# Gate products between the last recurrent job's links, and a border that TensorE does not wait at

**Trace summary.** How to read it: one execution, slowest core, us unless ns; L and a number is a source line. 1 busy time by engine, 2 the same in 40 slices (tenths; PEclk the granted TensorE clock), 3 DMA queues, 4 the chain that set the end, 5 groups by cost and what they waited for, 6 DMA issues and landing times.

```text
span 2082.3 us, 41400 instructions
## 1 busy us (share of the span) xinstructions
PE 1983.6 (95%) x18427; PEld 1756.8 (84%) x18427; DVE 1110.5 (53%) x2028; ACT 687.3 (33%) x1226; POOL 139.7 (7%) x134
## 2 busy tenths in 40 slices
PE   5998999999999999989999789999999999999997
PEld 2785444999999999989996578888858999999997
DVE  3235744575555552254645477687646655556223
ACT  3223545343333241132336422423113333334111
POOL 2000000000000000000005322222000000000000
PEclk9999999999999999999999799999999999999999
DMA  9024738122122223232210000000112221222322
GB/s 350 29 82 154 264 121 301 61 82 81 58 65 82 69 56 84 56 98 62 82 51 24 6 3 3 4 3 4 41 49 81 82 73 55 77 82 56 84 57 79
DMA packets 141522, 163.94 MB, mean 79 GB/s; under 512 B 2368, under 2 KB 106864, under 8 KB 141344
## 3 DMA queue, kind: packets, MB, share of 16 engines
q1 hardware_dynamic: 137872, 148.81, 22.1%
q0 software_dynamic: 3472, 12.48, 1.7%
HBM read 157.52 MB, written 3.75 MB: 77 GB/s over the span
## 4 chain that ended last, share of the span: by engine, by line
PE 87%; DVE 7%; DMA 3%; ACT 2%; issue 1%; POOL 0%; DVEq 0%; SPq 0%; ACTq 0%
PE ps L221 84%; DMA ring<-in_ada_w 2%; DVE work L2456 1%; PE ps L1222 1%; DVE work L493 1%; DVE small L1357 0%; PE ps L2236 0%; ACT work L1972 0%; PE ps L457 0%; PE ps L2218 0%; DVE x_lo_r L499 0%; DVE work L2011 0%; ACT work L1286 0%; PE ps L2225 0%; DVE work L2503 0%
## 5 line engine op out<-in xcount | busy, mean ns | idle before, releaser
L221 PE MATMUL ps<-x_hi_r,w_lo 128*128 128x320 f32 (+3 forms) x2240 | 522.2, 308 | 4.3 <-ACTq L205 3.3
L221 PE MATMUL ps<-x_lo_r,w_hi 128*128 128x320 f32 (+2 forms) x1792 | 425.8, 308 | 8.2 <-DVE g_lo L842 8.2
L221 PE MATMUL ps<-x_hi_r,w_hi 128*128 128x320 f32 (+2 forms) x1792 | 429.0, 311 | 0.9 <-issue 0.9
L221 PEld LDWEIGHTS ps<-x_hi_r,w_lo 128*128 128x128 f32 (+1 forms) x2240 | 374.4, 187 | 6.4 <-ACTq L205 3.5
L221 PE MATMUL ps<-work 64*64 64x64 f32 (+7 forms) x4762 | 330.2, 265 | 21.9 <-ACT work L1286 6.4
L221 PEld LDWEIGHTS ps<-work 64*64 64x64 f32 (+3 forms) x4762 | 219.7, 147 | 112.5 <-issue 69.3
L221 PEld LDWEIGHTS ps<-x_lo_r,w_hi 128*128 128x128 f32 x1792 | 306.6, 189 | 8.8 <-DVE g_lo L842 8.7
L221 PEld LDWEIGHTS ps<-x_hi_r,w_hi 128*128 128x128 f32 x1792 | 303.8, 188 | 1.4 <-issue 1.3
L673 DVE SCALAR_TENSOR_TENSOR work<-ps,par,work 128x511 f32<-128x511 f32 (+1 forms) x188 | 103.3, 549 | 262.7 <-ACT work L807 255.2
L721 DVE TENSOR_TENSOR w_lo<-ring,w_hi 128x1024 fp32r<-128x1024 f32 (+1 forms) x152 | 158.5, 1077 | 92.3 <-ACT w_hi L710 92.0
L710 ACT ACTIVATE w_hi<-ring 128x1024 fp32r<-128x1024 f32 (+1 forms) x152 | 135.6, 937 | 212.1 <-DMA ring<-in_ffn_down 184.8
(11 more groups left out here) (366 smaller groups left out, 2445.0 us busy)
## 6 DMA issues: line engine op xcount, KB each, us to landing
ring<-in_ada_w SPq DMA_DIRECT2D x24, 2048.0 KB, 8.1
ring<-in_ffn_up SPq DMA_DIRECT2D x44, 1024.0 KB, 7.2
ring<-in_ffn_down SPq DMA_DIRECT2D x16, 1408.0 KB, 7.0
ring<-in_l_w_in SPq DMA_DIRECT2D x11, 1024.0 KB, 5.2
ring<-in_l_w_out SPq DMA_DIRECT2D x4, 2048.0 KB, 8.2
ring<-in_l_w_in SPq DMA_DIRECT2D x3, 2048.0 KB, 10.2
h<-in_xT POOLq DMA_DIRECT2D x1, 2560.0 KB, 14.8
out_yT<-work POOLq DMA_DIRECT2D x2, 768.0 KB, 4.6
```

The costliest lines, as they stand in the source:

```text
L221: return pe.matmul(out, lhsT, rhs, start=first, stop=last)
```

**Starting point.**

| what | value |
| --- | --- |
| median of the runs | 2084.7 us |
| profiled execution, its own time | 2084.09 us |
| its span | 2082.3 us |
| TensorE busy | 95% of the span |
| last `ye` evacuated by VectorE | 1502.62 us |
| first mean starts behind the border | 1502.72 us |
| the weight load of the projection is issued | 1502.70 us |
| the projection's first units get their last gated tile, and TensorE goes on | 1541.04 us |

**Computes.**

```python
zc = zc + p['mu'] * (centred_shift(zc) - zc)
r, k, v, wd, ad, gd = jnp.split(zc, [...], axis=-1)
g = jax.nn.sigmoid(gd) @ p['g2']
...
def wkv_direction(i):
    ...
    return wkv_scan(r, jnp.exp(hsplit(logw)), kk, a, k_i, v, wkv0[i], reverse=(i == 1))
y_f, S_f = wkv_direction(0)
y_b, S_b = wkv_direction(1)
y = head_layernorm(y_f + y_b, p['ln_w'].reshape(HC, NC), p['ln_b'].reshape(HC, NC), WKV_LN_EPS)
y = y + jnp.sum(r * k * p['r_k'], axis=-1, keepdims=True) * v
oc = y.reshape(b, L, HC * NC) * g
...
merged = jnp.concatenate([oc, od], axis=-1)
return merged @ p['w_out'], (S_f, S_b, H_f, H_b)
```

**Change tried.** Eight pieces "gate" (half a gate product each, 320 columns, into PSUM banks 0 to 3) join the last job's order: five between its links, three behind the last link. `yi` stands between the first links instead of ahead of them. ScalarE copies each gate out there. After the recurrence TensorE drains and counts up but does not wait; its means wait for the data that they need. The weight loads wait for the last `yi` product in place of the border. VectorE makes each bonus product inside the loop over tiles in place of all four ahead of it.

```diff
+        def pass_phase(eng, who):
+            phase_no[who] += 1
+            eng.drain().then_inc(phase, 1)
...
         def wkv_last(n):
             return [("uw", n, q) for q in range(3)] + [("phi", n, q) for q in range(3)] + \
-                [("start", n, 0), ("z", n, 0), ("z", n, 1)] + \
-                [("yi", n, 0), ("yi", n, 1)] + [("chain", n, i) for i in range(9)] + [("ye", n, 0), ("ye", n, 1)]
+                [("start", n, 0), ("z", n, 0), ("z", n, 1), ("chain", n, 0), ("yi", n, 0), ("chain", n, 1), ("chain", n, 2),
+                 ("yi", n, 1), ("chain", n, 3)] + \
+                [piece for i in range(4, 9) for piece in (("gate", n, i - 4), ("chain", n, i))] + \
+                [("gate", n, 5), ("gate", n, 6), ("gate", n, 7), ("ye", n, 0), ("ye", n, 1)]
...
+                elif kind == "gate":
+                    g, (a, b) = i // 2, HALF[i % 2]
+                    if g >= 2:
+                        pe.wait_ge(sg("gate_read"), g - 1)
+                    ins = mm(pe, spair(g % 2, a, b), g2s[:, P * g:P * g + P], low(2, a, b))
+                    if i % 2 == 1:
+                        ins.then_inc(sg("gates"), 1)
...
+                elif kind == "gate" and i % 2 == 1:
+                    act.wait_ge(sg("gates"), i // 2 + 1)
+                    act.activation(gates_b[i // 2][:, :], spair(i // 2 % 2), ACT.Copy).then_inc(sg("gate_read"), 1)
...
-        MEAN_PAIR = (2, 3, 0, 1)
+        MEAN_PAIR = (0, 1, 2, 0)
...
             def mean(j):
+                if j < 2:
+                    pe.wait_ge(sg("gate_read"), 3 + j)
+                else:
+                    pe.wait_ge(*evacuated("ye", JOBS - 1, 0))
+                    pe.wait_ge(*evacuated("ye", JOBS - 1, 1))
+                if j == 3:
+                    pe.wait_ge(sg("y_centred"), 1)
...
-            def gates(j):
...
             for j in range(4):
-                gates(j)
                 sums(j)
                 unit(j % 2, ((4, 5), (4, 5), (0,), (1,))[j])
                 turn(j)
                 bonus(j)
...
         def post_act(act):
             for j in range(4):
-                act.wait_ge(sg("gates"), j + 1)
-                act.activation(gates_b[j][:, :], pair_ap(2), ACT.Copy).then_inc(sg("gate_read"), 1)
                 if j < 3:
                     square(j + 1)
...
         def post_dve(dve, ch):
-            for j in range(4):
-                dve.scalar_tensor_tensor(bonus_b[j][:, :], r_(j), pc("r_k", j), k_(j), ALU.mult, ALU.mult)\
-                    .then_inc(sg("rk_ready"), 1)
             for j in range(4):
                 dve.wait_ge(sg("st_root"), st0[j] + 1)
                 ch(dve.reciprocal(root(st0[j], 2), root(st0[j], 2)))
                 spread(dve, st0[j], st0[j] % 2, 2).then_inc(sg("st_rep"), 1)
+                dve.scalar_tensor_tensor(bonus_b[j][:, :], r_(j), pc("r_k", j), k_(j), ALU.mult, ALU.mult)\
+                    .then_inc(sg("rk_ready"), 1)
                 dve.wait_ge(sg("st_turned"), st0[j] + 1)
...
             wkv_pe(pe)
-            leave_phase(pe, PE_)
+            pass_phase(pe, PE_)
             begun = post_pe(pe)
...
                 if n == first_after_wkv:
-                    sp.wait_ge(phase, 4 * WKV_LEFT)
+                    sp.wait_ge(sg("wkv_yi"), 2 * JOBS)
```

More of the change, by code:

```diff
@@ L2607, in mean, with bonus @@
                 ins.then_inc(sg("y_mean"), 1)
-            def gates(j):
+            def bonus(j):
+                pe.wait_ge(sg("rk_ready"), j + 1)
                 if j == 0:
-                    pe.wait_ge(sg("y_centred"), 1)
+                    pe.wait_ge(sg("y_centred"), 3)
                 else:
                     pe.wait_ge(sg("bonus_read"), j)
[L2614 to L2620, removed]
                 for a, b in SEG:
@@ L2625, in sums @@
             def sums(j):
-                if j == 0:
-                    pe.wait_ge(sg("y_centred"), 2)
                 pe.wait_ge(sg("st_used"), st0[j])
@@ L2637, in unit @@
                 if 4 in ks:
-                    pe.wait_ge(sg("y_centred"), 3 + u)
+                    pe.wait_ge(sg("y_centred"), 4)
                     if u == 0:
@@ L2874, in _ @@
             pool.wait_ge(sg("stored"), 16 * outs[0])
-        WKV_LEFT = 4
         first_after_wkv = max(n for n, b in enumerate(blocks) if b[0] == "win") + 1
```

**Effect.** The edit hardly moved the run time (-0.38%).

The changed kernel takes 2074.2 us (median of five runs, 2072.59 to 2081.21) against 2084.37 us before in the same comparison; the ratio of the means is 0.9962, with a 95% interval of 0.9947 to 0.9976: some 8 us faster, 5 to 11 by the interval (the medians lie 10.2 us apart). The profiled execution was the slowest of the five, 2081.21 us with a span of 2079.4 us, and since TensorE's granted clock also drops elsewhere, at places that shift from run to run (0.97 against 1.00 from 104 to 300 us, 1.00 against 0.98 from 2000 to 2074 us, before against after), its span tells less of the change than the stretch that the change touches.

The account below looks back on a forecast made before the run. The prediction took TensorE to bound the stretch, mostly waiting around the last job's links, then at half clock. Its terms, 4.3 + 2 + 3.5 + 0.5 + 0.5 - 2 = 8.8 us saved, gave 2076.0 us, range 2073.0 to 2080.5.

Parts of the forecast that it names:

- Gate products taken off the path, 4.3 us: After the border: four gate products of 1.08 us each leave TensorE's path, saving 4.3 us.
- The clock kept, 3.5 us: Means and `ye`: the half clock's cost, 2.6 and 0.9 us, goes if TensorE stays busy enough for full clock.
- Pieces between links cost little, the last three about 1.2 us: Last job's links: 0.53 us pieces in 0.36 us gaps cost little; three behind the final link cost about 1.2 us net.
- The earlier start of the links, 0.5 us: `yi` products and their additions move between the first links, so links begin 0.5 to 1 us earlier; counted as 0.5.
- The weights arrive earlier, but that gives nothing of its own: Weight load issued earlier: no gain of its own, because the load was not waited for before.
- Bonus products, about 2 us: VectorE's four bonus products, 3.18 us on the chain, move into the loop; about 2 us should stay gone.
- The loss at the end, 0.8 us: End of the loop: VectorE's longer loop makes the first two units wait for the last gated tile, perhaps 0.8 us.
- The border's wait, 0.5 us: At the border after the recurrence: TensorE's wait leaves the path, saving 0.5 us.

**Why the time came out as forecast, and where the steps failed.**

The kernel took 2074.2 us where 2076.0 had been forecast, faster as forecast, but the sum behind the number missed in several terms. It added up to 8.8 us, while the stretch that the change touches, from the last job's first copy of its `W` out of PSUM to the first product on the last gated tile, got 6.06 us shorter (53.68 to 47.62 us). So it is in part luck that the number came so close: terms missed both ways, and for what the whole kernel gained beyond that stretch no cause is shown.

**The main cause.** Four gate products and their copies left the busy time behind the border (the point after the recurrence where all engines met), and went into time in which TensorE had waited for VectorE between the last job's links. With the gate products alone put back behind the border the stretch took 53.27 us, 5.65 us more than the changed kernel, and the whole kernel 1.0007 of the time before. With useless products of the same size left in the gaps as filler, so that only the place of the used products differed, it took 53.11 us. Moving that work freed 5.49 us behind the border. It was not free in the gaps, where the products cost some 2.6 us, but as TensorE no longer stood idle there, its clock stayed up, and that gave some 2.8 us back. The rest of the change is worth 0.41 us; together these are the 6.06 us. The gain needs a second part of the change: with the weight load alone moved back to the border, the stretch took 52.78 us.

**Gate products taken off the path, 4.3 us: right for TensorE, too small in all.** Each freed 1.1 to 1.2 us of TensorE, 4.5 us in all. The kernel with filler in the gaps shows 5.49 us, because ScalarE's 0.70 us copies, had they stayed behind the border, would also have stood ahead of the squares and the first root once the other waits were gone.

**The clock kept, 3.5 us: the mechanism was right, the gain was spent on the way.** The granted clock stayed at 1.00 (2.4 GHz) where it had fallen to 0.50 (1.2 GHz), and the means went from 7.00 to 4.59 us. Against empty gaps the full clock was worth some 2.8 us in the last link, `ye` and the means. But the pieces that hold it up cost 2.6 us: with useless filler in the gaps the stretch was only 0.16 us shorter than with empty gaps. The Trainium skill, "TensorE: Matmul & The Clock Gate", section "What's actually happening", says that the throttled state is the default and activity releases it; the traces agree, with 0.83 and 0.76 over the links with `ye` and over the means with empty gaps, and 1.00 with filler.

**"Pieces between links cost little, the last three about 1.2 us": the step that was mis-sized.** The forecast set a gap of 0.36 us against a piece of 0.53 us and put the five pieces between links at nothing. A link with a piece takes 1.00 us of a full TensorE, where a link alone took 0.72; those five cost some 1.3 us, and the three behind the last link about as much, 2.6 us in all where 1.2 was forecast.

**The earlier start of the links, 0.5 us: right at the start, nothing in the end.** With the `yi` products between the links, the first link started 1.2 us earlier (5.01 against 6.18 us from the start of the stretch), more than the forecast 0.5 to 1. But these products then stood among the links: with the gate products put back behind the border, the links took 7.35 us up to `ye` where they took 6.43 before, although only one of them, and not three, took 0.87 us instead of 0.72. So the first mean starts 0.85 us later than before, where the terms for links, pieces, `ye` and the border's wait promised 0.7 us earlier.

**"The weights arrive earlier, but that gives nothing of its own": wrong.** It was true only of the old timing. Before, 8.96 us lay between the issue of the load and the first product on it, and the load took 8.7 us to land: just enough. The change shortens everything between, so the load would have become the limit: put back at the border it took 8.69 us to land, TensorE waited 3.66 us, its clock dropped, and 5.16 us were lost. No term of the sum stood for it; the forecast was saved only because the change also moves the load.

**Bonus products, about 2 us: about half.** Before, VectorE's 3.18 us stood on the chain of waits, but TensorE was working for most of them and stood idle for only 0.50 us behind them. In the changed kernel, where the gate product no longer covers them, TensorE stands idle for 1.41 us behind them if they are put back ahead of the loop, and that costs 1.03 us. With the gate products still behind the border the move gained nothing: there the loop, from the first squares' sum to the last gated tile, took 31.30 us with the bonus products in it, and 30.41 before.

**The loss at the end, 0.8 us: right in kind.** From the last squares' sum to the last gated tile 7.41 us pass, 6.92 before: 0.49 us given back to VectorE's longer loop.

**The border's wait, 0.5 us: about right by the traces.** Neither this wait nor the place of the `yi` products was tried alone. With the gate products put back behind the border and TensorE passing it, 2.30 us lay between the start of `ye` and the first mean, 2.75 before, with `ye` itself as slow: 0.45 us.

The whole kernel's gain, 5 to 11 us by its interval, holds the 6.06 us of the stretch. Whether more was won elsewhere stays open: the changed kernel was not run again beside the kernels of the experiments, runs of the kernel before range from 2076.72 to 2085.89 us, and the clock drops at other places that differ between runs.

**What to carry to other kernels.**

Work moved into the gaps of a dependent chain must be priced against the whole cycle of the chain: here the cycle went from 0.72 to 1.00 us per link, and the move paid because what it freed (5.5 us) had been on the path, and because the full clock gave back what the pieces cost. Filler that only keeps the clock up gained 0.16 us. And when a stretch gets shorter, check every transfer that had just enough time in it: a load that nothing waited for before would have cost 5.16 us had it not been issued earlier.

**What the runs showed of the hardware.**

A late load was paid for twice in the kernel that issued it at the border: the 3.66 us that TensorE waited were followed by a first unit at a clock of 0.62 that took 3.84 us where it took 2.43 us at 1.00. Two loads of 2 MB, with nearly nothing else on the queues, ran at 390 to 409 GB/s in that trace. In the changed kernel TensorE was busy for 4.38 of 4.40 us of the means while 391 GB/s were loaded, and a mean took 1.1 us, as a gate product (1.08 us) of the same shape did with no load beside it.
